# Two output projections of a four-layer block: block-outer order and split operands

**Profiler page.** How to read it: one execution, slowest core, us unless ns; L and a number is a source line. 1 busy time by engine, 2 the same in 40 slices (tenths; PEclk the granted TensorE clock), 3 DMA queues, 4 the chain that set the end, 5 groups by cost and what they waited for, 6 DMA issues and landing times.

```text
span 2652.8 us, 42392 instructions
## 1 busy us (share of the span) xinstructions
PE 2576.1 (97%) x15909; PEld 2135.0 (80%) x15909; DVE 1873.7 (71%) x2609; ACT 1446.7 (55%) x2068; POOL 0.2 (0%) x4
## 2 busy tenths in 40 slices
PE   8899999989999999999999999999999999999998
PEld 7675998846888888888888888855999999865998
DVE  3665555746998989898998997774656655764655
ACT  2522334345787888888887886291443443353432
POOL 0000000000000000000000000000000000000000
PEclk9999999998999999999999999999999999999999
DMA  6527552585999999999999995202644552321551
GB/s 268 219 119 280 194 182 106 195 350 183 358 360 350 361 353 362 354 363 352 357 349 360 352 360 216 111 2 87 223 182 170 196 183 79 119 104 72 202 180 62
DMA packets 179287, 615.07 MB, mean 232 GB/s; under 512 B 13664, under 2 KB 71264, under 8 KB 157792
## 3 DMA queue, kind: packets, MB, share of 16 engines
q1 hardware_dynamic: 178736, 610.23, 62.5%
q10 hardware_dynamic: 432, 3.15, 0.3%
HBM read 612.28 MB, written 1.05 MB: 231 GB/s over the span
## 4 chain that ended last, share of the span: by engine, by line
PE 85%; DVE 9%; ACT 3%; DMA 2%; issue 1%; DVEq 0%; SPq 0%; ACTq 0%
PE psum L1773 8%; PE psum L1775 8%; PE psum L1774 8%; PE psum L383 6%; PE psum L385 6%; PE psum L384 6%; PE psum L581 4%; PE psum L1806 4%; PE psum L1804 4%; PE psum L1805 4%; PE psum L398 3%; PE psum L399 3%; PE psum L400 3%; PE psum L741 2%; DMA ring<-stream_dram 2%; PE psum L2207 1%
## 5 line engine op out<-in xcount | busy, mean ns | idle before, releaser
L1995 DVE TENSOR_TENSOR r_high<-ring,r_high 128x1024 fp32r<-128x1024 f32 x672 | 795.3, 1220 | 59.9 <-ACT r_high L1898 44.3
L1898 ACT ACTIVATE r_high<-ring 128x1024 fp32r<-128x1024 f32 x672 | 704.4, 1062 | 69.1 <-PE psum L1775 50.8
L383 PE MATMUL psum<-r_low,r_high 128*128 128x256 f32 x1408 | 400.2, 284 | 0.5 <-DVE r_high L547 0.4
L385 PE MATMUL psum<-r_low,r_high 128*128 128x256 f32 x1408 | 398.4, 283 | 0.0
L1773 PE MATMUL psum<-r_high 128*128 128x512 f32 x896 | 358.3, 400 | 0.2 <-DVE r_high L1986 0.2
L1775 PE MATMUL psum<-r_high 128*128 128x512 f32 x896 | 349.6, 390 | 0.0
L1774 PE MATMUL psum<-r_high 128*128 128x512 f32 x896 | 349.2, 390 | 0.0
L469 DVE TENSOR_TENSOR r_high<-ring,r_high 128x1024 fp32r<-128x1024 f32 x264 | 307.0, 1217 | 10.5 <-ACT r_high L431 10.3
L384 PE MATMUL psum<-r_high 128*128 128x256 f32 x1056 | 298.8, 283 | 0.0
L383 PEld LDWEIGHTS psum<-r_low,r_high 128*128 128x128 f32 x1408 | 269.9, 192 | 5.8 <-DVE r_high L547 1.2
L443 ACT ACTIVATE arena<-psum 128x256 f32<-128x256 f32 x88 | 33.8, 384 | 440.7 <-PE psum L385 438.3
(11 more groups left out here) (522 smaller groups left out, 4283.0 us busy)
## 6 DMA issues: line engine op xcount, KB each, us to landing
ring<-stream_dram SPq DMA_DIRECT2D x160, 1536.0 KB, 6.5
ring<-stream_dram SPq DMA_DIRECT2D x224, 768.0 KB, 7.4
ring<-stream_dram SPq DMA_DIRECT2D x224, 512.0 KB, 5.9
ring<-stream_dram SPq DMA_DIRECT2D x224, 256.0 KB, 4.2
arena<-bias_dram ACTq DMA_DIRECT2D x2, 1024.0 KB, 7.9
pack<-pack_dram SPq DMA_DIRECT2D x1, 1664.0 KB, 16.9
const<-const_dram SPq DMA_DIRECT2D x1, 1060.0 KB, 13.3
x<-x_dram SPq DMA_DIRECT2D x1, 1024.0 KB, 4.9
```

The lines of the kernel that those rows point to most:

```text
L383: pe.matmul(dst, hi, f["x_hi"][:, k, :], start=(k == 0), stop=False)
L385: ins = pe.matmul(dst, lo, f["x_hi"][:, k, :], start=False, stop=(k == KD - 1))
L1898: act.activation(dst, src, ACT.Copy).then_inc(sem("moe_w_hi"), 1)
L1995: ins = dve.tensor_tensor(lo, src, hi.bitcast(f32), SUB)
```

**Old kernel.**

| what | before |
|---|---|
| time, median of 3 | 2657.16 us |
| profiled execution's span | 2652.8 us |
| PE busy | 2576.1 us (97%) |
| DVE busy | 1873.7 us (71%) |
| ACT busy | 1446.7 us (55%) |
| projection of the differential attention | from 583.55 us |
| projection of layer 1 | from 2414.60 us |
| granted TensorE clock in both | 1.00 |

**Task.**

```python
def diff_attention(...):
    ...
    o = rms_norm(o, subln) * (1.0 - lambda_init)
    return o.reshape(B, T, DIFF_HEADS * DIFF_V_DIM).astype(xn.dtype) @ w_o

x = x + diff_attention(h, ...)      # 256x1024 @ 1024x1024
h = rms_norm(x, o_ln_ffn[j])
...
o, oc = mixer(h, hc, ...)           # ends in concat(...) @ l1_w_out
x = x + g1 * o
x = x + g2 * swiglu_2(modulate(x, n_ffn, sh2, sc2), wg, wu, wd)
```

**Change tried.** Both projections go through new functions. The rows' block 0 is still multiplied in float32, straight from the ring. Blocks 1 to 7 of the weights, and the rows of these blocks in two pieces, are split by ScalarE and VectorE in the order of `OUT_STEPS`, and TensorE makes three products for each. The block is the outermost loop for blocks 0 to 5; blocks 6 and 7 are then done tile by tile and half by half, and the adds are signalled there: one signal for the first tile, one for each half of the second. VectorE does its small work (the modulation of the next block, the diagonal for the gate) after the split of block 3, and `spread_pe` runs after block 3. Three buffers of layer 1 are moved. The other two output projections stay as they are.

```diff
+        OUT_STEPS = ("x0", 1, 2, "x1", 3, 4, 5, 6, 7)
+        X_HALF = {"x0": slice(1, 4), "x1": slice(4, 8)}
...
+        def out_split_act(act, f, late=None):
+            for s in OUT_STEPS:
+                if s == "x1" and late:
+                    act.wait_ge(sem(late[0]), late[1])
+                if s in X_HALF:
+                    ins = act.activation(f["xh"][:, X_HALF[s], :], f["lhs"][:, X_HALF[s], 0:T], ACT.Copy)
+                else:
+                    if s == 1 or s % 3 == 0:
+                        slot_ready(act, f["n0"] + s // 3)
+                    ins = act.activation(f["hi"][:, s - 1, :], out_weights(f, s), ACT.Copy)
+                ins.then_inc(sem("piece_hi"), 1)
+
+        def out_split_dve(dve, f, meanwhile):
+            for i, s in enumerate(OUT_STEPS):
+                dve.wait_ge(sem("piece_hi"), f["piece0"] + i + 1)
+                if s in X_HALF:
+                    ins = dve.tensor_tensor(f["xl"][:, X_HALF[s], :], f["lhs"][:, X_HALF[s], 0:T],
+                                            f["xh"][:, X_HALF[s], :].bitcast(f32), SUB)
+                else:
+                    ins = dve.tensor_tensor(f["lo"][:, s - 1, :], out_weights(f, s), f["hi"][:, s - 1, :].bitcast(f32), SUB)
+                ins.then_inc(sem("piece_lo"), 1)
+                if s == 3:
+                    meanwhile()
+
+        def out_split_pe(pe, f, spread=None):
+
+            def part(k, j, hf):
+                dst, tk = psum[:, 2 * j + hf, :], slice(j * P, (j + 1) * P)
+                cols = slice(hf * 512, hf * 512 + 512)
+                if k == 0:
+                    return pe.matmul(dst, f["lhs"][:, 0, tk], out_weights(f, 0)[:, cols], start=True, stop=False)
+                xh, xl, hi, lo = f["xh"][:, k, tk], f["xl"][:, k, tk], f["hi"][:, k - 1, cols], f["lo"][:, k - 1, cols]
+                pe.matmul(dst, xh, hi, start=False, stop=False)
+                pe.matmul(dst, xh, lo, start=False, stop=False)
+                return pe.matmul(dst, xl, hi, start=False, stop=(k == KD - 1))
+
+            for k in range(6):
+                if k == 0:
+                    slot_ready(pe, f["n0"])
+                else:
+                    pe.wait_ge(sem("piece_lo"), f["piece0"] + OUT_STEPS.index(k) + 1)
+                for j in range(NT):
+                    for hf in range(2):
+                        ins = part(k, j, hf)
+                if k % 3 == 2:
+                    ins.then_inc(w_used[(f["n0"] + k // 3) % RING], 1)
+                if k == 3 and spread:
+                    spread()
+            pe.wait_ge(sem("piece_lo"), f["piece0"] + N_OUT_STEPS)
+            for j in range(NT):
+                for hf in range(2):
+                    for k in (6, 7):
+                        ins = part(k, j, hf)
+                    if j + 1 == NT and hf:
+                        ins.then_inc(w_used[(f["n0"] + 2) % RING], 1)
+                    elif j + 1 == NT or hf:
+                        ins.then_inc(sem("out_tile"), 1)
...
+        o_split = split_out("o_out", hT, 10240, 17408, 6144, 8192, 2 * N_QKV)
...
-            ada_mods_dve(dve, 1)
+            out_split_dve(dve, o_split, lambda: ada_mods_dve(dve, 1))
...
+            act.wait_ge(sem("mix_fm_act"), 1)
+            out_split_act(act, o_split, ("mix_fm", 2))
...
-            out_proj_pe(pe, FIRST["o_out"], hT, range(NT))
+            out_split_pe(pe, o_split)
...
-        l1_B, l1_tmp, l1_diag = ar(21504, 1024), ar(22528, 1024), ar(25600, 1024)
+        l1_split = split_out("l1_out", m_mixT, 10240, 17408, 27648, 6144, L1_PIECE0 + 2 * len(W_L1))
+        l1_B, l1_tmp, l1_diag = ar(24576, 1024), ar(26624, 1024), ar(25600, 1024)
...
-            out_tile_pe(pe, n_out, lambda k: m_mixT[:, k, :], 0, True, False)
-            spread_pe(pe, 4, l1_diag)
-            out_tile_pe(pe, n_out, lambda k: m_mixT[:, k, :], 1, False, True)
+            out_split_pe(pe, l1_split, lambda: spread_pe(pe, 4, l1_diag))
...
+            act.wait_ge(sem("at_o"), at_n["act"])
+            out_split_act(act, l1_split)
...
-            spread_diag_dve(dve, 1, 2, 0, l1_diag)
+            out_split_dve(dve, l1_split, lambda: spread_diag_dve(dve, 1, 2, 0, l1_diag))
             spread_out_dve(dve, 4, l1_B)
             out_x_dve(dve, FIRST["l1_out"], l1_B, l1_tmp)
```

More of the change, by code:

```diff
@@ L591, in out_proj_pe, with split_out @@
                 out_tile_pe(pe, n0, lambda k: lhs[:, k, :], j, t == 0, t + 1 == len(tiles))
+        OUT_STEPS = ("x0", 1, 2, "x1", 3, 4, 5, 6, 7)
+        N_OUT_STEPS = len(OUT_STEPS)
+        X_HALF = {"x0": slice(1, 4), "x1": slice(4, 8)}
+        def split_out(name, lhs, hi, lo, xh, xl, piece0):
+            whi, wlo = [parts(o, 7 * D, "p (k n) -> p k n", k=7) for o in (hi, lo)]
+            x_hi, x_lo = [parts(o, 2048, "p (k t) -> p k t", k=KD) for o in (xh, xl)]
+            return {"n0": FIRST[name], "lhs": lhs, "hi": whi, "lo": wlo, "xh": x_hi, "xl": x_lo, "piece0": piece0}
@@ new lines, in out_weights @@
+        def out_weights(f, k):
+            return slot_of[(f["n0"] + k // 3) % RING][:, (k % 3) * D:(k % 3) * D + D]
+        def out_split_act(act, f, late=None):
[9 more added lines that the diff above has]
+                ins.then_inc(sem("piece_hi"), 1)
@@ L2327, in program @@
                     (1152, (("l0_k_gain_2", 2),)), (256, (("l0_q_gain_2", 2),)))
-        L0_PIECE0 = 2 * N_QKV
+        L0_PIECE0 = 2 * N_QKV + N_OUT_STEPS
         n_l0 = FIRST["l0_in"]
@@ L2739, in program @@
                     (5, 0, 2))
-        L1_PIECE0 = 2 * N_QKV + 8
+        L1_PIECE0 = L0_PIECE0 + 8
         n_l1 = FIRST["l1_in"]
@@ L2961, in l1_pe @@
             pe.wait_ge(sem("at_o"), at_n["pe"])
-            n_out = FIRST["l1_out"]
-            out_tile_pe(pe, n_out, lambda k: m_mixT[:, k, :], 0, True, False)
-            spread_pe(pe, 4, l1_diag)
-            out_tile_pe(pe, n_out, lambda k: m_mixT[:, k, :], 1, False, True)
+            out_split_pe(pe, l1_split, lambda: spread_pe(pe, 4, l1_diag))
         def l1_act(act):
```

**Forecast.** TensorE was taken to bound the kernel at both projections; -5.4 us for each and +1.6 us for layer 1's late adds summed to -9.2 us, giving 2648 us, between 2644 and 2652.5.

**After the run.** The edit hardly moved the run time (-0.18%).

The kernel with the change takes 2650.52 us, the median of 20 executions (2648.19 to 2652.33), against 2655.31 us (2650.00 to 2658.82) for 20 executions of the kernel before. The ratio is 0.9982 with a 95% interval of 0.9977 to 0.9988, so the change is worth 4.8 us, between 3.2 and 6.1.

What follows compares the result with a forecast made beforehand.

Steps and rivals of the forecast that it cites:

- within 0.2%: Whole kernel: time changes by at most 0.2%, chance 0.11; faster by more had 0.86, slower by more 0.03.
- The short products replace the float32 ones: Both projections on TensorE: 3.5 us of float32 plus 84 short products (18.9 us), 5.4 us less on the path, twice.
- The feared rival: Both projections: short products at 0.39 to 0.40 us, 3.5 + 33 us each, whole 2676 us; slower by over 0.2%: 0.03.
- The splits fit beside it: Both projections: ScalarE (1.06 us a block) and VectorE (1.22 us) stay ahead of TensorE's 2.7 us; block 1 is tight.
- Layer 1's adds come late: End of layer 1's projection: last add about 3.1 us after TensorE instead of 1.5, 1.6 us lost.
- Everything behind the last add stays as it was: After layer 1's projection: the sum held no term for this stretch; its only loss was 1.6 us for late adds.

**Why the prediction was nearly right on the gain at the two places, and almost twice too high in sum.**

The forecast was 2648 us, 9.2 us below the 2657.16 us of the kernel before; measured were 2650.5 us and a gain of 4.8 us. The two times lie close in part by luck: in 20 executions the kernel before took 2655.31 us, 1.85 us less than in the three that the forecast started from. What came, a change of 0.18%, was in the class "within 0.2%", which had been given a chance of 0.11.

The main cause of the gain is that TensorE needs less time for both projections: the chain through a projection went from 27.75 to 22.8 us. The main cause of what is missing is a fall of TensorE's clock behind layer 1's projection, with fillers (products that feed nothing and keep TensorE busy) ahead of real work.

- **The short products replace the float32 ones at an overlapped pace of 0.225 us, so TensorE needs 22.4 us instead of 27.75.** Right. The products came every 0.228 us, the float32 block 0 took 3.70 us and not 3.5, and the projection took 22.8 us. The feared rival, a pace of 0.39 us, did not happen: that is the recorded duration of one, and the next starts 0.23 us later. Measured gain at the attention's projection: 4.96 us for 5.4. The page "FP8 and Floating Point Precision" of the Trainium skill (section "TensorE Precision Notes") counts four passes for a true float32 product; the paces here roughly agree, 0.867 to 0.228 us, a ratio of 3.8.
- **The splits fit beside it.** Right. ScalarE and VectorE were done some ten microseconds before the last product, and TensorE waited for no piece.
- **Layer 1's adds come late and lose 1.6 us.** Right. The last add ended 3.3 us after the first filler began, instead of 1.7, and the net gain to the last add was 3.27 us for a forecast 3.8. With one more signal, for the first half of the first tile, 1.3 us came back.
- **Everything behind the last add stays as it was.** This is the step that failed; the sum took the lateness of VectorE as its only price. While the adds ran, TensorE stood idle for 3.35 us instead of 1.38. In both traces of the whole change its clock then fell to 1.2 GHz for about 6.8 us, and the seven filler products that stand ahead of the next feed-forward's gate products in its queue were the last thing waited for, their last one starting about 2 us after the data was ready: from the last add to the second gate product 14.48 and 14.27 us instead of 11.87, so 2.4 to 2.6 us of the 3.27 were gone. Of these 0.35 us lie ahead of the transposes, in the hand-over from ScalarE's root to VectorE (last add to transposes 3.64 us instead of 3.29). They have another cause, which was not found: they came with the clock at 1.00 too (three more fillers), and stayed away with the extra signal. The rest, 2.0 to 2.3 us, is the clock's. With three more fillers in the idle stretch (0.78 us left) the clock stayed at 1.00 and the stretch took 12.22 us; with the extra signal (1.65 us left) it took 11.87 us and the kernel 2642.8 us, ratio 0.9969. Taking the fillers out of the kernel before (4.80 us of idleness) brought the drop without any of the change, but a shorter one, which cost 0.65 us.

So the two projections gained 8.2 us with the late adds counted (4.96 + 3.27), and the seam behind layer 1's projection took back 2.4 to 2.6 us, 2.0 to 2.3 of them by the clock, which leaves about 5.7 us. At this seam the clock fell in the three traces with 3.35, 3.35 and 4.80 us of idleness and held in the five with 0.78 to 3.00 us. The timed executions agree: the time lost to the low clock was 28.1 and 27.0 us with the change, 24.0 in the kernel before, 24.5 with three more fillers and 23.8 with the extra signal. That the drop there follows from the idleness is shown; how much idleness it takes, and whether it then always comes, is not.

Between these 5.7 us and the measured 4.8 us (interval 3.2 to 6.1) about 0.9 us stay open, less than the interval's width. From the attention's last add to layer 1's projection the five traces with the first projection changed took 1803.1 to 1804.7 us (mean 1804.1), the three without 1802.3 to 1803.8 (mean 1802.9). The clock falls in that stretch at the start of layer 1's attention, behind 1.97 us of idleness that all kernels have: in all five, and in one of the three, the kernel before without fillers. Whether the change brings that drop or the executions differ by chance, eight traces do not tell; the time lost to the low clock in the timed executions with only the attention's projection changed, 25.5 us against 24.0, is within its noise of 1.8 us. Nor do the times of the kernels separate all of this: the intervals of the change alone (0.9975 to 0.9993 in its second timing) and of the one with more fillers (0.9967 to 0.9985) overlap, so the seam is judged by the traces and by the listed clocks. The late start of the attention's projection in the first trace with the change (+2.35 us, the clock at half around 574 us) is not shown to be a cost of the change: with only that projection changed it started at 579.20 us, against 583.55 before, and the mean start is 582.95 us in the five traces with the new form there and 582.73 us in the three without. The low clock just ahead of it, in code that the change does not touch, came in three of those five and in none of the three, which is too few to decide.

**What to carry to other kernels.**

A pace read from the chain of waits in another stage carried over well to new products of the same shape; a recorded duration would have been wrong by 70%. When work on the bounding engine gets shorter, list what the other engines still owe behind its last instruction and when each signal is given: moving a reduction's end together delays all signals, and the idle time it opens on TensorE can cost clock as well. Fillers that protect the clock are sized to an idle stretch; after a change that moves the stretch they have to be sized again, and those that stand ahead of real work can become the chain.

**What the runs showed of the hardware.**

TensorE's clock is not settled by the length of one idle stretch: it fell behind 1.97 us at the start of layer 1's attention in six of eight traces and not in the other two, and held at 1.00 behind 3.00 us at layer 1's projection in one. The low spell lasted about 6.8 us twice and 3.4 us once at the same seam. A matmul that stands in the queue behind others is recorded as starting before they end: behind fillers the first gate product's start lay 0.52 us ahead of the next one's, with a free queue 0.22 us, so a cut at such a start can hide 0.3 us. In windows of 4 us over a whole trace, the clock below full speed (one minus the clock, times the time) adds up to 24.0 us in the kernel before and 29.4 and 31.4 in the two traces of the change, most of it in seams that the change does not touch.
